# Two input chunks on ScalarE's DMA queue, and another split of the last tile's final arithmetic, in a hybrid decoder layer on 8 cores

**Profile.** One profiled execution on the slowest core, in us unless ns is written; L12 is line 12 of the kernel. 1 busy time (PEld: TensorE's weight loads), 2 busy tenths in 40 slices (PEclk: granted clock), 3 DMA queues, 4 the chain that ended last, 5 costly groups with the idle time before them and its releaser, 6 DMA issues.

```text
span 359.7 us, 6734 instructions; the slowest of 8 cores (358.3 to 359.7 us)
## 1 busy us (share of the span) xinstructions
PE 348.5 (97%) x2639; PEld 332.8 (93%) x2639; DVE 272.5 (76%) x511; ACT 211.0 (59%) x410; POOL 45.5 (13%) x78
## 2 busy tenths in 40 slices
PE   7999999999999999999999999999999999999991
PEld 7899999999998899988999889988999899999881
DVE  3768999684886868668688776987788787797456
ACT  3678789773555346543565434754589898681322
POOL 8601000020100000000002000030222425100002
PEclk9999999999999999999999999999999999999998
DMA  7987433312033000330003300153369587830003
GB/s 184 307 276 251 164 119 117 118 24 117 2 119 118 2 0 4 115 118 0 2 1 119 117 2 0 54 182 116 120 234 306 209 305 245 232 117 2 2 0 118
DMA packets 7819, 41.69 MB, mean 116 GB/s; under 512 B 873, under 2 KB 1418, under 8 KB 3820
## 3 DMA queue, kind: packets, MB, share of 16 engines
q1 hardware_dynamic: 7356, 40.74, 33.7%
q10 hardware_dynamic: 432, 0.52, 0.4%
HBM read 40.21 MB, written 1.05 MB: 115 GB/s over the span
## 4 chain that ended last, share of the span: by engine, by line
PE 78%; DVE 8%; DMA 7%; ACT 5%; issue 1%; SPq 0%; DVEq 0%; ACTq 0%
PE bank L1831 40%; PE bank L1952 10%; PE bank L2018 6%; PE bank L1879 4%; PE bank L1868 4%; PE bank L654 3%; DMA gate<-in_w_own 3%; PE bank L1845 2%; PE bank L1846 2%; DMA gate<-in_memT 2%; DVE x_lo L449 2%; DMA x_raw<-in_first 2%; PE bank L718 1%; PE bank L1976 1%; PE bank L1936 1%; ACT x_hi L307 1%
## 5 line engine op out<-in xcount | busy, mean ns | idle before, releaser
L1831 PE MATMUL bank<-wvka_lo,x_hi 128*128 128x272 f32 (+1 forms) x224 | 64.7, 289 | 0.0
L1831 PE MATMUL bank<-wvka_hi,x_lo 128*128 128x272 f32 (+1 forms) x224 | 64.3, 287 | 0.0
L1831 PE MATMUL bank<-wvka_hi,x_hi 128*128 128x272 f32 (+1 forms) x224 | 64.1, 286 | 0.0
L1157 ACT ACTIVATE keep<-bank 128x512 f32<-128x512 f32 x28 | 16.8, 599 | 53.5 <-PE bank L1846 53.5
L1831 PEld LDWEIGHTS bank<-wvka_hi,x_hi 128*128 128x128 f32 x224 | 42.3, 189 | 0.3
L1831 PEld LDWEIGHTS bank<-wvka_hi,x_lo 128*128 128x128 f32 x224 | 42.2, 189 | 0.3
L1831 PEld LDWEIGHTS bank<-wvka_lo,x_hi 128*128 128x128 f32 x224 | 42.3, 189 | 0.0
L1483 DVE TENSOR_TENSOR wT_lo<-bank,wT_hi 128x512 fp32r<-128x512 f32 (+1 forms) x32 | 21.6, 674 | 24.9 <-ACT wT_hi L1193 24.6
L1467 DVE TENSOR_TENSOR_SCAN prod<-keep,carry 128x256 f32<-128x256 f32 x56 | 39.5, 747 | 0.0
L1193 ACT ACTIVATE wT_hi<-bank 128x512 fp32r<-128x512 f32 (+1 forms) x32 | 18.7, 585 | 32.1 <-PE bank L1868 32.0
L1952 PE MATMUL bank<-kd_hi,x_hi 128*128 128x256 f32 x112 | 31.7, 283 | 0.7 <-DVE kd_lo L1553 0.7
(11 more groups left out here) (341 smaller groups left out, 1059.7 us busy)
## 6 DMA issues: line engine op xcount, KB each, us to landing
x_raw<-in_xT SPq DMA_DIRECT2D x7, 1024.0 KB, 6.0
x_raw<-in_x_pre SPq DMA_DIRECT2D x5, 1024.0 KB, 6.4
x_raw<-in_w_gate SPq DMA_DIRECT2D x4, 1024.0 KB, 5.8
wo_raw<-in_w_out SPq DMA_DIRECT2D x4, 1024.0 KB, 9.4
x_raw<-in_w_gv SPq DMA_DIRECT2D x3, 1024.0 KB, 7.3
x_raw<-in_w_own SPq DMA_DIRECT2D x4, 512.0 KB, 9.5
x_raw<-in_w_mem SPq DMA_DIRECT2D x2, 1024.0 KB, 6.1
x_own<-in_x_pre SPq DMA_DIRECT2D x2, 1024.0 KB, 7.6
```

Source lines behind the costliest of these rows:

```text
L1157: last = nc.scalar.activation(buf[:, s], z, ACT.Sigmoid, scale=scale)
L1831: last = nc.tensor.matmul(out, a, b, start=start, stop=stop)
```

**Starting point.**

| what | value |
|---|---|
| time, median of 3 (lowest to highest) | 362.55 us (362.01 to 362.78) |
| the profiled execution's own time | 361.4 us |
| its span, slowest core (all cores) | 359.7 us (358.3 to 359.7) |
| PE (TensorE) busy | 348.5 us, 97% of the span |
| DVE, ACT, POOL busy | 272.5, 211.0, 45.5 us |
| PE's last product ends | 352.2 us |
| DVE's norm weight product of tile 1 (L1631, 1024 columns in one) | 353.53 us, 1.28 us long |
| ScalarE's last step for 1/deviation of tile 1 (L1316) | 354.77 us, 0.29 us long |
| DMA issues of `out` from ScalarE's queue, time to landing | 256 KB 2.2 us, 128 KB 2.0 us |
| data moved by DMA from 2 to 3, 3 to 4, 4 to 5, 5 to 6 us | 264, 189, 166, 151 GB/s |
| the same from 13 to 14, 14 to 15, 15 to 16 us | 377, 395, 390 GB/s |

**Computes.**

```python
def _layer(x, mem, w_in, w_a2, b_a, gla_nw, w_mkv, w_out, ln_g, ln_b):
    proj = x @ w_in                       # 3088 columns: q, k, v, gates, low-rank decay of three mixers
    ...                                   # gated linear attention, stick-breaking attention, memory attention
    mix = jnp.concatenate([o_gla * silu(gg), o_sb * silu(sg), o_mem * silu(mg)], axis=-1)
    y = mix @ w_out
    return _layer_norm(ALPHA * x + y, ln_g, ln_b)     # (x - mean) * rsqrt(var + eps) * g + b over 1024 columns
```

**Change tried.** Chunks 1 and 3 are issued from ScalarE's queue, ahead of its table load; SyncE issues 0, 2, 4, 5, 6 and 7. In the last tile (tile 1) VectorE weights the columns 768 to 1023 first, in an instruction of their own, then 0 to 511 and 512 to 767. ScalarE scales columns 768 to 1023, GpSimd shifts them, and SyncE stores them. VectorE finishes the other two pieces, and ScalarE's queue stores these.

```diff
@@ block.sync, project_own
-            for c in range(1, NC):
+            for c in (2, 4, 5, 6, 7):
                 sp.dma_start(chunk_raw(c), ins["first"][slice(*CHUNKS[c])].rearrange("k p c -> p k c")).then_inc(chunk_loaded[c], 16)
@@ block.scalar, project_own
+            for c in (1, 3):
+                act.dma_start(chunk_raw(c), ins["first"][slice(*CHUNKS[c])].rearrange("k p c -> p k c")).then_inc(chunk_loaded[c], 16)
             load_table(nc, EXP_LN_SET)
@@ block.sync, after_own
         sp.dma_start(out[0], y[:, 0, :]).then_inc(out_stored, 16)
+        sp.wait_ge(shifted, 2)
+        sp.dma_start(out[1, :, LAST_COLUMNS[-1]], y[:, 1, LAST_COLUMNS[-1]]).then_inc(out_stored, 16)
@@ block.gpsimd
         nc.gpsimd.tensor_tensor(y[:, 0, :], y[:, 0, :], ln_c[:, :], ALU.add).then_inc(shifted, 1)
+        pool.wait_ge(scaled, 2)
+        nc.gpsimd.tensor_tensor(y[:, 1, LAST_COLUMNS[-1]], y[:, 1, LAST_COLUMNS[-1]], ln_c[:, LAST_COLUMNS[-1]], ALU.add).then_inc(shifted, 1)
@@ block.scalar, after_own
         deviation(1)
-        for n, cols in enumerate(LAST_COLUMNS):
+        act.wait_ge(weighted, 2)
+        nc.scalar.activation(y[:, 1, LAST_COLUMNS[-1]], y[:, 1, LAST_COLUMNS[-1]], ACT.Copy, scale=rstd[:, 1:2]).then_inc(scaled, 1)
+        for n, cols in enumerate(LAST_COLUMNS[:-1]):
             act.wait_ge(final, n + 1)
             act.dma_start(out[1, :, cols], y[:, 1, cols]).then_inc(out_stored, 16)
@@ block.vector, weight(s)
-            nc.vector.scalar_tensor_tensor(y[:, s, :], y[:, s, :], mean_var[:, s, 0:1], ln_w[:, :], ALU.subtract, ALU.mult
-                                           ).then_inc(weighted, 1)
-            dve.wait_ge(weighted, s + 1)
+            for cols in (LAST_COLUMNS[-1:] + LAST_COLUMNS[:-1] if s else (slice(0, D),)):
+                nc.vector.scalar_tensor_tensor(y[:, s, cols], y[:, s, cols], mean_var[:, s, 0:1], ln_w[:, cols], ALU.subtract, ALU.mult
+                                               ).then_inc(weighted, 1)
+            dve.wait_ge(weighted, 1 + s * len(LAST_COLUMNS))
@@ block.vector, the end
-        for cols in LAST_COLUMNS:
+        for cols in LAST_COLUMNS[:-1]:
             nc.vector.scalar_tensor_tensor(y[:, 1, cols], y[:, 1, cols], rstd[:, 1:2], ln_c[:, cols], ALU.mult, ALU.add
                                            ).then_inc(final, 1)
```

**Estimate beforehand.** The prediction took TensorE to be busy almost without a gap between start and end. From 362.55 us it took 0.45 us for the end and added 0.2 us for the start: 362.3 us, range 361.2 to 363.3.

**After the run.** Run time went up by 0.52%.

| what | before | after |
|---|---|---|
| time, median of 6 each | 362.63 us | 364.47 us |
| ratio to the kernel before, 95% interval | | 1.0052 (1.0040 to 1.0065) |
| the profiled execution's own time | 361.4 us | 364.33 us |
| its span, slowest core (all cores) | 359.7 us (358.3 to 359.7) | 362.3 us (359.8 to 362.3) |
| chunk 0's first words begin (8 cores) | 3.4 to 4.0 us | 5.3 to 8.0 us |

One of the six executions of the changed kernel, 383.83 us with one pair of cores at a clock of 0.91, is left out of the ratio (the medians count all six). The kernel is slower by 0.5%, 1.9 us.

What follows compares the result with a forecast made beforehand.

Steps and rivals of the forecast that it cites:

- That TensorE is the bound in the middle, so that a shift at the start is paid at the end: Between start and end TensorE is busy almost without a gap, so a start shift counts unless a later wait swallows it.
- A later chunk 0 without a term of its own: At the start, two queues share engines: chunk 0 later, unsized; chunk 2 at 11.2 us in place of 9.8.
- 0.8 us had been forecast: At the start, TensorE begins chunk 2 some 1.4 us later and finishes the chunks about 0.8 us later.
- a wait ahead of the decay turn would swallow 0.3 us: Behind the chunks, the wait for the second half of gq, landing at 20.82 us, takes 0.3 us of the delay.
- The end, 0.45 us sooner: In the last tile, ScalarE issues two stores in place of three, 0.45 us each, so the end comes 0.45 us sooner.
- GpSimd's quarter: In the last tile, GpSimd's share of the third piece takes a quarter of 2.36 us, 0.6 us.
- The way to a slower kernel: At the start, interleaved queues make chunk 2 over 1.5 us late, nothing absorbs it; start 1.2 us slower, 363.3 us.
- The hopeful case: At the start, the second queue lifts 151 to 189 GB/s; chunks and gq land a microsecond earlier: 361.1 us.

**Why the prediction was wrong.**

**The main cause.** The kernel became 0.52% slower (1.9 us) because the chunk that TensorE needs first no longer lands first. Two later chunks (1 and 3), issued from ScalarE's queue, shared the 16 DMA engines with chunk 0 on SyncE's: from 3 to 8 us the queues moved 241 and 266 packets, 0.69 and 0.40 MB, in sum what one queue had moved (1.07 MB). The words of chunk 0 began at 5.3 to 8.0 us in place of 3.4 to 4.0 us, TensorE idled 2.5 to 4.4 us ahead of it, and then worked for a time at the lower clock. With the start's change alone the kernel took 0.83% more than before (3.0 us). With one queue at the start, chunk 0 put behind chunks 1 and 3 and the new end kept, it took 0.77% more. The Trainium skill's "DMA: Bandwidth & Descriptors" (Issuing engines are not separate DMA queues) says that transfers run on the same 16 engines and interleave whichever engine started them, and that issuing from several saves only sequencer time; the 1.09 MB against 1.07 MB agree. On four of the eight cores up to 0.9 us of the wait had another source: VectorE's first step on chunk 0 took 0.75 to 1.20 us beside a memset of GpSimd, and 0.3 us on the other four.

**That TensorE is the bound in the middle, so that a shift at the start is paid at the end: right.** The decay turn, two small products a little behind the chunks, came 2.8 us later in the mean of the cores (24.16 against 21.39 us), the spans grew by 2.1 us (360.9 against 358.8 us), and the end had given back about 0.4 us of the difference.

**A later chunk 0 without a term of its own: the step that failed.** The prediction named the shared engines and a later chunk 0, and then gave this lateness no size and no term in the sum. It carried only chunk 2, from 9.8 to 11.2 us. On the slowest core the sum comes out as follows. TensorE's first product of chunk 0 came 4.16 us later (8.88 against 4.72 us). The products of chunk 0 took 0.86 us more (2.80 against 1.94 us), and the six constant products behind them 0.66 us more (2.16 against 1.50 us), both in the slow stretch behind the idle time. Against these 5.68 us stood 1.80 us of slack: 0.52 us of idle time ahead of chunk 1, and 1.28 us of waits between there and the end of the chunks (11.58 us before, 10.30 us after). The constant products are no slack, as they run in either case; here they held TensorE for 2.16 us with the words of chunk 1 already made (at 11.65 us). What leaving them out would give was not run. So the chunks ended 3.9 us later there (24.14 against 20.26 us) and 2.9 us later in the mean of the cores, where 0.8 us had been forecast.

**The sizing that was at hand.** The first piece of chunk 0 has rows of 2,112 bytes and chunk 1's have 3,136. An estimate by equal bytes says that chunk 0's 264 KB needed some 530 KB moved. It took more, 1.2 MB up to 8.0 us on the slowest core, 0.73 MB of them by ScalarE's queue. SyncE's queue had moved 0.47 MB by then, more than that piece's 0.27 MB, so parts of later transfers had gone ahead of its last part. Why was not tried.

**The clock: not in the prediction at all.** Behind TensorE's idle stretch the products of chunk 0 started 0.21 to 0.23 us apart on the slowest core, all twelve of them, where before only the first three did and the rest were 0.12 to 0.13 us apart. On two cores (3 and 7) the slow pace set in only within chunk 0. On core 0 of the same run the granted clock read 0.50, the 1.2 GHz level, from 8 to 10 us, behind 3.6 us without products, and 1.00 from 12 us on. With 19 in place of 7 constant products ahead of chunk 0, and nothing else changed, the loss fell from 0.52% to 0.23%: about 1 us net was the clock's. "TensorE: Matmul & The Clock Gate" of the Trainium skill (What's actually happening) has the same two levels, 1.2 GHz after idleness and 2.4 GHz after sustained work; the 0.50 behind the idle stretch and the 1.00 later agree.

**That a wait ahead of the decay turn would swallow 0.3 us: right in kind, and too small to matter.** Of the slowest core's 3.9 us, 0.4 us went there, and about 0.5 us between there and the last product.

**The end, 0.45 us sooner: right.** With the new end alone (all chunks from SyncE) the ratio was 0.9988 (0.9974 to 1.0002), a best estimate of 0.4 us whose interval reaches no change. In the traces the stretch behind the last product shrank from 7.64 to 7.16 us in the mean of the cores, and to 7.11 us with the whole change. The terms were less exact: GpSimd's quarter took 0.82 us, not 0.6, and VectorE's last piece took 0.95 us beside it in place of 0.48 us; ScalarE's part took 0.51 us, not 0.4. SyncE's store was issued 1.5 us behind 1/deviation (359.48 against 358.01 us) where 1.2 us had been reckoned.

**The way to a slower kernel** was named as chunk 2 over 1.5 us late, at 363.3 us. Chunk 2 was 1.9 us late on the slowest core (its words began at 11.71 against 9.79 us), and that cost nothing, as its products could begin only at 15.40 us behind those of chunk 1. The late chunk that cost was chunk 0, and the time was 364.47 us, outside the range of 361.2 to 363.3 us. The hopeful case, that a second queue lifts the rate of 3 to 6 us, brought nothing: that rate rose on the slowest core (from 151 to 189 GB/s to 199 to 227 GB/s), but from 3 to 8 us the sum stayed the same.

**What to carry to other kernels.**

Here a second DMA queue added next to no bandwidth to a load that already kept the engines busy (1.09 against 1.07 MB); it changed who landed first, in favour of the queue with the larger packets. The advice that follows is drawn from the failed orders; no run tried a second queue that holds only late chunks. Put on it only what is needed later than everything in the first queue, and give the lateness of the very first tile its own line in the sum, to be held against the slack behind it. If TensorE must wait for that tile, add to the wait the products that will run at the lower clock behind it, and do not count filler products as slack: they run even when the next tile is there.

**What the runs showed of the hardware.**

- DMA issues that stand behind ScalarE's table load in the program start while it runs: issue at 0.85 us, load from 0.82 to 2.10 us.
- The two queues took turns by packet: 205 and 216 packets, 0.59 and 0.60 MB, with rows of one size (5 to 10 us, with the second queue issued late); 241 and 266 packets, but 0.69 and 0.40 MB, with rows of unlike size.
- VectorE's last piece of 256 columns took 0.95 us with GpSimd busy on its own 256 columns beside it, and 0.48 us before.
- VectorE's cast of 256 columns took 0.75 to 1.20 us on the four cores where it ran beside GpSimd's memset of 1024 columns, and 0.29 to 0.34 us on the other four.
- On the slowest core the granted clock read 1.00 while products of 272 columns started 0.22 us apart, the pace of the lower level; the distance of equal products showed a pace that the record did not.
